# Modulation groups 6 to 9 accumulated on VectorE instead of TensorE, and the third norm's set split in two

### What does this kernel compute?

```python
# first block, layers i = 0 (conv) and 1 (pool)
s_lat = jax.nn.silu(c)
sh, sc, gt = jnp.split((s_lat @ w_mod[i] + b_mod[i])[:, None, :], 3, axis=-1)
h = _rms(x, norm_g[i]) * (1.0 + sc) + sh
o = _conv_mixer(h, ...) if i == 0 else _pool_mixer(h, ...)
x = x + gt * o
# conv mixer
a, b, g = jnp.split(h @ w_in, 3, axis=-1)
y = a * jax.nn.sigmoid(b)
y = depthwise_conv(y, dw, width=31) + db
y = jax.nn.silu(_layernorm(y, ln_g, ln_b)) * jax.nn.silu(g)
return y @ w_out
# second block: six columns of modulation, from silu(c_2) @ w_ada_2 + b_ada_2
h = modulate(rmsnorm(x, g_norm1), shift1, scale1)
# ... stick-breaking attention, retention, merge, gated residual, norm, feed-forward, gated residual
```

### Which lines change?

- TensorE computes groups 0 to 5, and VectorE accumulates from group 6 on (LATE_GROUP 10 to 6), so 18 groups instead of 14. The accumulations now begin inside the convolution (LATE_IN) and are counted out anew at all later places; four stand between the first value tile and the first query tile.
- TensorE's chunks beyond the first 16 have a ring of 4 in gs_sb instead of one of 5, each requested when the chunk four places earlier has been read. VectorE's ring of 3 is requested by GpSimd's queue from the end of the first norm's sets on, ahead of the copies of y (spread_y), and further chunks between the copies.
- The set of groups 12 to 15 becomes two sets of two. The set of the second norm, and the second of the two for the third norm, are turned amid the last output tile of the layer before (last_tile), and ScalarE copies and takes them in update_steps.
- Three of the eight constant matrices of TensorE's taps move to the place of sq, and are built once the first norm's squares have been read.

```diff
-    items = [("pick_h",), ("sk", 0), ("own_h",), ("sv", 0), ("late_sum", 3), ("sq", 0), ("late_turn", 8), ("split", 2), ("sq", 1), ("br", 0), ("scores", 0), ("late", 2)]
+    items = [("pick_h",), ("sk", 0), ("own_h",), ("sv", 0), ("late", 4), ("late_sum", 5), ("sq", 0), ("late_turn", 9), ("split", 2), ("sq", 1), ("br", 0), ("scores", 0), ("late", 2)]
     fill = [("br", 1), ("br", 2), ("br", 3), ("rg", 0), ("rg", 1), ("rg", 2)]
...
         items += [("split", 2 * g + 3), ("late", 2), ("sk", g + 1), ("late", 2), ("after", g), fill[2 * g], ("attend", g)]
-        items += [("split", 2 * g + 4), ("late", 2), ("sv", g + 1), fill[2 * g + 1], ("late_sum", 4 + g), ("scores", g + 1), ("late_turn", 9 + g)]
+        items += [("split", 2 * g + 4), ("late", 2), ("sv", g + 1), fill[2 * g + 1], ("late_sum", 6 + g), ("scores", g + 1), ("late_turn", 10 + g)]
         items += [("late", 2)] if g < 2 else []
...
 CHUNK_RING = 3
-EARLY_RING = 5
-MOD_SETS = ((0, 1), (1, 1), (2, 1), (3, 1), (4, 2), (6, 4), (10, 2), (12, 4), (16, 2), (18, 2), (20, 2), (22, 2))
+EARLY_RING = 4
+MOD_SETS = ((0, 1), (1, 1), (2, 1), (3, 1), (4, 2), (6, 4), (10, 2), (12, 2), (14, 2), (16, 2), (18, 2), (20, 2), (22, 2))
 MAX_SET = 4
-M_CONV_GATE, M_POOL_NORM, M_POOL_GATE, M_MIX_NORM = (i + 1 for i in range(4, 8))
-LATE_GROUP = 10
+M_CONV_GATE, M_POOL_NORM, M_POOL_GATE, M_MIX_NORM = (i + 1 for i in (4, 5, 6, 8))
+LATE_GROUP = 6
 N_EARLY = MOD_CHUNKS * LATE_GROUP
...
+LATE_IN = ((7, 10, 13), (7, 10, 13), (8, 11), (8, 11))
...
         mod_chunk = place("mod_chunk", v, CHUNK_RING * 2 * MOD_G, F32)[:, :].rearrange("p (s k c) -> p s k c", s=CHUNK_RING, k=2)
-        early_chunk = [mod_chunk[:, i] for i in range(CHUNK_RING)]
-        early_chunk += [place(f"early_chunk_{i}", var + (92 + 4 * i) * K, 2 * MOD_G, F32)[:, :].rearrange("p (k c) -> p k c", k=2)
-                        for i in range(EARLY_RING - CHUNK_RING)]
         csil = blocks(place("csil", v + 12 * K, KB * PAD_W, F32), PAD_W)
...
         first_chunk = [t[:, :].rearrange("p (s k c) -> p s k c", s=4, k=2) for t in (y_flat, gs_flat)]
+        early_chunk = [first_chunk[1][:, i] for i in range(EARLY_RING)]
         sa = blocks(place("sa", v1 + 32 * K, 2048, F32), T)
...
         assert quad_at[-1] + 512 * QUADS <= v
-        quad_at += [v + 16 * K, v + 18 * K, v1 + 48 * K + 4 * (N_OWN_CONST + TB * OWN + 8)]
+        quad_at += [v1 + 40 * K, v1 + 42 * K, v1 + 48 * K + 4 * (N_OWN_CONST + TB * OWN + 8)]
         quad = [place(f"quad_{k}", o, 128 * QUADS, F32)[:, :].rearrange("p (i g c) -> p i g c", i=QUADS, g=4) for k, o in enumerate(quad_at)]
...
         GAIN_AT = {0: 0, 2: 8, 3: 0}
+        NORM_SET = {2: M_POOL_NORM - 1, 3: M_MIX_NORM - 1}
         NORM_NO = {0: 0, 2: 1, 3: 2}
...
                 slot = (c - N_FIRST) % EARLY_RING
-                if c >= N_FIRST + EARLY_RING:
-                    sp.wait_ge(mod_read, c - EARLY_RING + 1)
-                else:
-                    sp.wait_ge(mods_ready, FIRST_GROUPS)
+                sp.wait_ge(mod_read, c - EARLY_RING + 1)
                 sp.dma_start(early_chunk[slot], mod_stream[c // MOD_CHUNKS, c % MOD_CHUNKS]).then_inc(chunk_in[slot], 16)
...
             for k in range(KB):
+                if k == 5:
+                    pool.wait_ge(sq_used, KB)
                 dw = c_stage[:, C_QDW + 4 * QUADS * k:C_QDW + 4 * QUADS * (k + 1)].rearrange("p (i g) -> p i g", g=4)
...
+            late_loaded = [0]
+            def load_late(n):
+                for l in range(late_loaded[0], late_loaded[0] + n):
+                    c, slot = N_EARLY + l, (N_EARLY + l - N_FIRST) % CHUNK_RING
+                    if l >= CHUNK_RING:
+                        pool.wait_ge(late_step, l - CHUNK_RING + 1)
+                    pool.dma_start(mod_chunk[:, slot], mod_stream[c // MOD_CHUNKS, c % MOD_CHUNKS]).then_inc(late_in[slot], 16)
+                late_loaded[0] += n
+            pool.wait_ge(mods_ready, FIRST_GROUPS)
+            load_late(CHUNK_RING)
             for j in range(4):
...
-            for c in range(N_EARLY, N_CHUNKS):
-                slot = (c - N_FIRST) % CHUNK_RING
-                if c >= N_EARLY + CHUNK_RING:
-                    pool.wait_ge(late_step, c - CHUNK_RING - N_EARLY + 1)
-                else:
-                    pool.wait_ge(mod_read, N_EARLY)
-                pool.dma_start(mod_chunk[:, slot], mod_stream[c // MOD_CHUNKS, c % MOD_CHUNKS]).then_inc(late_in[slot], 16)
+                load_late(len(LATE_IN[j]) if j < 3 else N_LATE - late_loaded[0])
...
                                   k == 0, k == KB - 1, (tile_done if h and m else half_ready) if k == KB - 1 else None)
+                        if h == 0 and m == 1:
+                            mod_turn(NORM_SET[u])
                         if h == 1 and m == 0:
...
-            LATE_AT = {(N_POOL + 2, 1): (mod_turn, 6), (N_POOL + 5, 1): (late_sum, 1), (N_POOL + 7, 3): (late_sum, 2)}
+            LATE_AT = {(N_CONV + 8, 0): (late_sum, 0), (N_CONV_OUT + 2, 3): (late_sum, 1),
+                       (N_POOL + 4, 0): (late_sum, 2), (N_POOL + 5, 0): (mod_turn, 6), (N_POOL + 6, 2): (late_sum, 3), (N_POOL_OUT + 1, 3): (late_sum, 4)}
...
             for j in range(2, 5):
-                tile_lows_last(N_CONV + 2 * j, mod_quarter)
+                tile_lows_last(N_CONV + 2 * j, late_quarters(N_CONV + 2 * j, mod_quarter))
                 tile_lows_last(N_CONV + 2 * j + 1, mod_quarter, amid=(lambda: conv_taps(3)) if j == 4 else None)
...
             split_ready(N_POOL)
-            tile_by_halves(2, N_POOL, 0, lambda: late_sum(0), (None, tile_done))
+            tile_by_halves(2, N_POOL, 0, lambda: None, (None, tile_done))
             for i in range(1, 8):
...
-                        act.wait_ge(mod_read, N_EARLY)
+                        act.wait_ge(pe_taps_done, KB)
                 elif u == 0 and k >= SQ_RING:
...
+            def copy_set(i):
+                first, n = MOD_SETS[i]
+                act.wait_ge(mod_read, reads_of(first + n))
+                act.wait_ge(mod_summed, i)
+                nc.scalar.activation(mod_copy[:, :], at_ps[:, 3, 0:TILE_W], ACT.Copy).then_inc(mod_copied, 1)
+            def take_set(i):
+                first, n = MOD_SETS[i]
+                act.wait_ge(mod_summed, i + 1)
+                nc.scalar.activation(set_cols(mods, first, n), set_ps(n), ACT.Copy).then_inc(mods_ready, 1)
...
                     split(n0 + j + 2, (n0 + j) % 2)
+                    if j == 2:
+                        copy_set(NORM_SET[u])
                     for m in range(2):
...
                         squares(u, 2 * j + m, x_sb[:, 2 * j + m, :])
+                take_set(NORM_SET[u])
                 log_table()
...
                 nc.scalar.activation(sa[:, 2:4, :], ps[:, (n + 1) % 2], ACT.Sigmoid).then_inc(sig_ready, 1)
-                if j in (1, 3):
-                    copy_set(4 + j // 2)
+                if j == 1:
+                    copy_set(4)
                 if j == 0:
...
-                if j in (1, 3):
-                    take_set(4 + j // 2)
+                if j == 1:
+                    take_set(4)
                 if j:
...
                     nc.scalar.activation(g_hi[:, 2 * j + m, :], pool_b[:, m, 0:T], ACT.Copy).then_inc(g_hi_ready, 1)
-                if j == 0:
-                    copy_set(6)
-                elif j == 2:
-                    take_set(6)
             for j in range(4):
...
                 done(n)
+                if j == 0:
+                    copy_set(6)
                 if j == 3:
...
                 split(n + 2, n % 2)
+                if j == 1:
+                    take_set(6)
                 if j == 3:
...
                     chunk = mod_chunk[:, i % CHUNK_RING].rearrange("p k c -> p (k c)")
-                    vec = csil[:, kb, PAD_C:PAD_C + 1] if p == 0 else c2_silu[:, kb:kb + 1]
+                    vec = csil[:, kb, PAD_C:PAD_C + 1] if LATE_GROUP + 2 * p < N_MOD_GROUPS // 2 else c2_silu[:, kb:kb + 1]
                     dve.wait_ge(late_in[i % CHUNK_RING], 16 * (l // CHUNK_RING) + 16)
...
                         split(n, n % 2)
+                    late(LATE_IN[j].count(t))
                     for m in range(2):
...
             split(N_CONV + 11, 1)
+            late(2)
             root_there(1)
...
             split(N_CONV_OUT + 1, (N_CONV_OUT + 1) % 2)
-            update_steps(N_CONV_OUT, 2, "conv", 0, (3, 3, 2))
+            update_steps(N_CONV_OUT, 2, "conv", 0, (2, 2, 2))
...
                     split(n + 2, n % 2)
-                late((3, 3, 2, 0)[j])
+                late((3, 3, 4, 0)[j])
             dve.wait_ge(gs_ready, 8)
...
-            update_steps(N_POOL_OUT, 3, "pool", 8, (3, 3, 0))
+            update_steps(N_POOL_OUT, 3, "pool", 8, (4, 2, 0))
             dve.wait_ge(x_updated, 2 * KB)
```

More of the change, by code:

```diff
@@ L1401, in norm_by_halves @@
                     half_hi(k, 1)
[L1404 to L1415, removed]
             act.wait_ge(cols_in_s, 16)
```

### What did one profiled run look like?

One profiled execution on the slowest core, in us unless ns is written; L12 is line 12 of the kernel. 1 busy time (PEld: TensorE's weight loads), 2 busy tenths in 40 slices (PEclk: granted clock), 3 DMA queues, 4 the chain that ended last, 5 costly groups with the idle time before them and its releaser, 6 DMA issues.

```text
span 811.0 us, 11682 instructions; the slowest of 8 cores (805.8 to 811.0 us)
## 1 busy us (share of the span) xinstructions
PE 774.6 (96%) x4968; PEld 582.9 (72%) x4968; DVE 442.5 (55%) x614; ACT 242.2 (30%) x332; POOL 73.0 (9%) x135
## 2 busy tenths in 40 slices
PE   3999999999999999999999999999999999999985
PEld 1576465665778888787899789888887787656643
DVE  2448595958787789956688554628235230220001
ACT  2425122132672543324335131423231013121101
POOL 4004041240001000110010001101000000000000
PEclk9999999999999999999999999999999999999998
DMA  9979886935126333684482999898756899999993
GB/s 245 328 238 271 283 224 213 265 88 205 52 99 241 129 126 134 202 269 152 157 281 72 325 335 298 276 302 256 240 200 197 285 322 332 332 342 339 339 334 134
DMA packets 36387, 191.82 MB, mean 237 GB/s; under 512 B 4720, under 2 KB 4976, under 8 KB 21104
## 3 DMA queue, kind: packets, MB, share of 16 engines
q1 hardware_dynamic: 24768, 151.82, 57.0%
q0 software_dynamic: 11136, 37.95, 14.8%
q10 hardware_dynamic: 432, 1.31, 0.4%
HBM read 182.21 MB, written 0.26 MB: 225 GB/s over the span
## 4 chain that ended last, share of the span: by engine, by line
PE 80%; DMA 7%; DVE 6%; ACT 3%; issue 2%; POOL 1%; SPq 0%; DVEq 0%; ACTq 0%
PE ps L1050 15%; PE ps L692 13%; PE ps L649 9%; PE ps L651 8%; PE ps L650 8%; PE ps L701 7%; DMA w_raw<-w_stream 4%; PE at_ps L931 3%; DMA spread<-ypad 2%; PE at_ps L789 2%; PE at_ps L1210 2%; PE at_ps L756 1%; ACT w_hi L1307 1%; PE at_ps L1142 1%; PE at_ps L1017 1%
## 5 line engine op out<-in xcount | busy, mean ns | idle before, releaser
L649 PE MATMUL ps<-h_hi,w_hi 128*128 128x512 f32 (+1 forms) x304 | 113.9, 375 | 2.7 <-DVE h_lo L1839 1.7
L651 PE MATMUL ps<-h_hi,w_lo 128*128 128x512 f32 (+1 forms) x304 | 110.1, 362 | 0.0
L650 PE MATMUL ps<-h_lo,w_hi 128*128 128x512 f32 (+1 forms) x304 | 109.9, 362 | 0.0
L692 PE MATMUL ps<-h_hi,w_hi 128*128 128x512 f32 x240 | 95.9, 400 | 0.0
L692 PE MATMUL ps<-h_lo,w_hi 128*128 128x512 f32 x240 | 93.7, 390 | 0.0
L1050 PE MATMUL ps<-w_raw,h_own 128*64 128x256 f32 x736 | 84.1, 382 | 0.8 <-DVE h_own L2112 0.8
L1918 DVE SCALAR_TENSOR_TENSOR y_sb<-ypad,cols,y_sb 128x512 f32<-128x512 f32 x112 | 75.2, 748 | 0.4 <-ACT y_sb L1453 0.4
L1707 DVE TENSOR_TENSOR w_lo<-w_raw,w_hi 128x2048 fp32r<-128x2048 f32 x28 | 64.1, 2289 | 20.4 <-ACT w_hi L1307 20.4
L1050 PEld LDWEIGHTS ps<-w_raw,h_own 128*64 128x64 f32 x736 | 51.0, 137 | 29.0 <-issue 3.2
L649 PEld LDWEIGHTS ps<-h_hi,w_hi 128*128 128x128 f32 x304 | 57.3, 188 | 16.2 <-issue 5.4
L1783 DVE SCALAR_TENSOR_TENSOR mod_acc<-mod_chunk,c_silu,mod_acc 128x1024 f32<-128x1024 f32 x42 | 53.9, 1282 | 23.1 <-DMA mod_chunk<-mod_stream 21.3
(11 more groups left out here) (272 smaller groups left out, 1214.9 us busy)
## 6 DMA issues: line engine op xcount, KB each, us to landing
w_raw<-w_stream SPq DMA_DIRECT2D x119, 1024.0 KB, 11.2
mod_chunk<-mod_stream POOLq DMA_DIRECT2D x56, 512.0 KB, 6.2
spread<-ypad POOLq DMA_DIRECT2D x64, 131.0 KB, 6.2
mod_chunk<-mod_stream SPq DMA_DIRECT2D x15, 512.0 KB, 8.3
early_chunk<-mod_stream SPq DMA_DIRECT2D x9, 512.0 KB, 9.1
y_sb<-mod_stream SPq DMA_DIRECT2D x8, 512.0 KB, 11.6
gs_sb<-mod_stream SPq DMA_DIRECT2D x8, 512.0 KB, 15.6
w_raw<-w_stream SPq DMA_DIRECT2D x6, 512.0 KB, 16.7
```

What stands on the lines that cost most here:

```text
L649: nc.tensor.matmul(out_ap, a_hi, b_hi, start=start, stop=False, skip_group_check=True)
L650: nc.tensor.matmul(out_ap, a_hi, b_lo, start=False, stop=False, skip_group_check=True)
L651: last = nc.tensor.matmul(out_ap, a_lo, b_hi, start=False, stop=stop, skip_group_check=True)
L692: nc.tensor.matmul(ps[:, bank, m, :], w_hi[:, slot, k, c], part[:, k, :], start=k == 0 and part is src_hi, stop=False, skip_group_check=True)
```

### What were the times without the change?

| | before |
|---|---|
| median of 3 runs | 813.3 us (813.19 to 814.06) |
| profiled execution, its own time | 812.83 us |
| its span on the slowest core | 811.0 us |
| TensorE busy | 774.6 us, 96% of the span |
| VectorE busy | 442.5 us, 55% |
| ScalarE busy | 242.2 us, 30% |
| chain that ended last | PE 80%, DMA 7%, DVE 6%, ACT 3%, issue 2%, POOL 1% |
| DMA | 191.82 MB, mean 237 GB/s |

### What was predicted before the run?

The prediction took TensorE as the engine that never rests around the convolution. From 813.3 us it took 5 of gain and added 8 of loss (some 10, perhaps 2 given back): 816.3 us, range 809.5 to 822.

### What happened to the run time?

Slower: a run takes 0.89% more time than it did.

| | before | changed |
|---|---|---|
| median on one chip, 10 runs each | 813.78 us (811.95 to 815.33) | 821.13 us (818.76 to 822.93, and one of 884.03) |
| ratio, with its 95% interval | 1 | 1.0089 (1.0072 to 1.0105) |
| mean span of the eight cores in the profiled execution | 808.8 us | 816.4 us |
| mean granted clock of TensorE, by core | 0.988 to 0.998 | 0.978 to 0.990 |

By the medians the kernel became 7.35 us slower, by the ratio 7.2.

The account below looks back on a forecast made before the run.

Parts of the forecast that it names:

- 16 steps of 0.57 us leave TensorE, 9.1 us: Around the convolution: 24 chunks minus 8 take 16 modulation steps of 0.57 us off TensorE, 9.1 us.
- VectorE hides only part, so that 5 us are left of the gain: In the convolution: VectorE's waits hide three or four accumulations in middle stages, the last holds sums back; 5 us gain left.
- the 7.4 that the forecast had coming off this stretch at the most: Convolution stretch: 9.1 us off TensorE, 1.7 us added by two sums and one turn; 7.4 us could come off.
- The sum at the start of the attention part waits some 10 us: Ahead of the first query tile: four accumulations and a late fourth chunk end the sum at 464.5 instead of 454.3.
- 456.2 and 6.2: Start of the attention part: fourth chunk requested at about 456.2, takes 6.2 us to land, giving 462.6.
- The lower bound: Chunk comes quickly, wait 6 us, weight stream gives back 3, VectorE's slack holds 7 us of gain: about 809.5 us.
- Weights that land meanwhile give back 2 us: After the attention-start wait: weights TensorE waited for afterwards land during it, giving back perhaps 2 us.

### Why the time was forecast about right, and which steps were wrong

The change moved 16 modulation chunks (512 KB pieces of the modulation matrices) from TensorE to VectorE, was forecast to slow the kernel from 813.3 to 816.3 us (809.5 to 822), and measured 821.1 against 813.8 us. The main cause was named: at the start of the attention part TensorE has to sum over the partitions what VectorE accumulates from four chunks, it stands until they are accumulated, and the last of them is requested too late, as there are three buffers (the ring). The trace shows that stop at 9.4 to 11.0 us on the eight cores. With this chunk requested ahead and the sum put behind the first three own tiles (the products for a core's own 64 tokens, which follow) it was gone and the kernel took 808.4 and 808.5 us, and with all three such stops taken away 804.2 to 805.5 us (0.9905 of the kernel before). The work that was moved is therefore not what costs time, but where its sums stand. The net loss came out low, 3 us instead of 7. The gain was some 4 us larger than forecast, and the loss some 8 us larger, as two more waiting sums and the granted clock were not in the forecast. These errors have opposite signs, so that the total missed by 4 us only is in part luck.

- **16 steps of 0.57 us leave TensorE, 9.1 us.** Right. From 60 us to the second norm the modulation steps took TensorE 13.4 us before and 4.6 after, from start to start and as the mean of the cores. On one core the taps' results are all added 11.7 us sooner (188.7 where it was 200.4), and the second norm's tile begins 9.0 us sooner as the mean of eight.
- **VectorE hides only part, so that 5 us are left of the gain.** Wrong, this was mis-sized: 9.0 us are left. The sum counted the 5.67 us for which VectorE waited for the first half of the taps, and not the further wait for the second half, 2.74 us in that stage and 3.64 in the next. A stage of the convolution of 35.0 us (101.61 to 136.62) with 8.4 us of such idle time and three accumulations of 1.28 should take 30.4 us, and it took 30.0 (100.41 to 130.41). The next stage had 8.6 us of idle time and took 29.6 us where it was 35.9, and only the last one grew, from 27.9 to 28.8 us. The 9.0 us are also more than the 7.4 that the forecast had coming off this stretch at the most (the 9.1 less 1.7 for two sums and a turn); where the further 1.6 come from is not shown.
- **The sum at the start of the attention part waits some 10 us.** Right: 9.4 to 11.0 us on the eight cores, on one of them three accumulations in 4.05 us, 2.97 us for the fourth chunk and 1.28 for the last. With the chunk requested ahead the wait is 7.3 us. The Trainium skill, page "PSUM — Partial Sum Buffer", section "Engine vs sequencer instructions", says that matmuls start and complete in program order; this trace agrees, as the matmuls of the first query tile, whose operand was ready at 448.8, began at 458.7 behind the sum. (The working has a slip without weight: 456.2 and 6.2 make 462.4 and not 462.6. The lower bound comes to 809.3 by its own terms, not 809.5.)
- **Weights that land meanwhile give back 2 us.** Half of it shows: TensorE's waits for weights fell from 6.9 to 5.9 us as the mean of the cores. The total gained nothing by it, as from the first own tile (7.7 us later as the mean of the cores) to the end (7.6 us later) the delay stayed what it was, part of that stretch being at half clock. With the clock kept up by unread matmuls the stretch took 354.1 us, where it was 356.1 in the changed kernel and 356.2 before.
- **Nothing was said of the other sums.** A term left out, at a price of 4.0 us of waiting as the mean of the cores. The sum of groups 12 and 13 waits 1.5 to 2.1 us behind three accumulations, and that of 14 and 15 waits 0.9 to 3.1 us behind four, of which the last has its chunk 2.2 to 4.4 us late on the ring of three, the fault of the long wait once more. With these two sums half a tile later the kernel gained a further 3 to 4 us (808.4 to 805.4 or less).
- **The granted clock was taken as unchanged.** Also left out, and as large: behind a wait of 3.0 us TensorE was granted 0.50 (1.2 GHz of 2.4) for 6 us, and in and behind the long one for 10 to 14 us. With unread matmuls ahead of the three sums, which fill the idle time and bring no sum forward, the clock stayed at 1.00, the ratio to the kernel before fell from 1.0089 to 1.0028, and the mean span from 814.8 to 810.6 us. So some 4 to 5 us of the loss are the half clock (which short wait brings it differed by core; behind the long one all eight had it). The Trainium skill, page "TensorE: Matmul & The Clock Gate", section "What's actually happening", has the throttled state as the default, which activity releases. By that rule a stop of TensorE can cost more than its length, and the trace agrees for the long one (1.00 before the stop, 0.50 behind it), while ten of the sixteen short ones left the clock at 1.00.

The account of the mean core: 9.0 us gained up to the second norm; 14.0 us of waits and about 3 us of half clock and added sums and turns lost by the first own tile, which starts 7.7 us late; the same 7.6 us at the end.

### What carries over to other kernels?

Work that is moved off the bounding engine is only free if its result is asked for late: put the instruction that consumes it behind work whose operands are there, since in an in-order queue one waiting sum holds everything. Count the burst against the ring: with four accumulations on a ring of three, the fourth chunk is requested only when the first has been read, however early the other three were loaded (2.2 to 3.7 us of waiting here; none with one buffer more). And price a stop of TensorE with what the granted clock does behind it.

### What did the runs show that had not been expected?

- Short waits brought the half clock on some cores only. Behind the first short wait (1.5 to 2.1 us) it showed on two of eight cores, behind the second (0.9 to 3.1 us) on four, behind the long one on all eight. The length alone does not decide: 1.98 us on one core brought some 3 us at about half, 3.03 us on another over 6 us, and 3.11 us on a third left it at 1.00. What decides was not tried.
- The landing time of the fourth chunk changed with the order of the work: requested at 451 us, with TensorE standing, it took 5.4 us, and with the sum put behind the own tiles, so that they took weights at the same time, 10.8 us (requested at 446 us on another core). That the weights are the cause was not tried. The Trainium skill, page "DMA: Bandwidth & Descriptors", section "Anatomy of one DMA — SWDGE (gpsimd) path", has 2.0 us and the bytes over 436 GB/s for a transfer on GpSimd's path, an estimate of 3.2 us for 512 KB. In this trace the shortest of 72 was 3.6 us, the median 5.8 and the longest 14.8, so that figure is a lower bound here, where other streams share the DMA engines.
- Moving the sum alone made the late chunk later still, and the wait came back where TensorE next needed VectorE (6.13 us): taking away the visible wait of one engine showed the one that had hidden behind it.
